# Later turns of the gated columns, earlier weight splits, and a later modulation sum in a two-block transformer kernel

## What was changed

1. In the feed-forward all turns of unit j now stand in the middle of unit j + 1, those of the last unit in the middle of the first down unit. ScalarE's copies of the turned columns move with them.
2. In the second unit of the query projection ScalarE splits the weights ahead of copying the first queries' turns.
3. Ahead of the latent norm's squares (ScalarE) and scaling (VectorE), both engines now split the first chunk of ("ctx", 2).
4. The modulation's fourth sum moves from the middle of ("w_in", 4) to behind it, and ScalarE's copy of it behind that unit's copies.

```diff
@@ tensor_program
             if j > 1:
                 tensor_ada_spread(k, pe, j - 2, 7)
-            if 1 <= j <= 4:
+            if 1 <= j <= 3:
                 tensor_ada_sum(k, pe, j - 1, 6)
         tensor_unit(k, pe, ("w_in", j), "w_in", middle)
+        if j == 4:
+            tensor_ada_sum(k, pe, 3, 6)
...
             if 1 <= j <= 8:
                 tensor_ada_sum(k, pe, 3 + j, 6)
-            if j % 2:
+            if j:
                 tensor_turn_hidden(k, pe, j - 1)
         tensor_unit(k, pe, ("gate_up", j), "ffn", earlier)
-        if j % 2 or j == k.D_FF // 256 - 1:
-            tensor_turn_hidden(k, pe, j)
+
+    def turn_last():
+        tensor_turn_hidden(k, pe, k.D_FF // 256 - 1)
     for n, r0 in enumerate(range(0, k.KF, k.KD)):
         for half in range(2):
-            tensor_unit(k, pe, ("down", r0, half), f"down{n}")
+            tensor_unit(k, pe, ("down", r0, half), f"down{n}", turn_last if r0 == half == 0 else None)
@@ scalar_program
         scalar_unit(k, act, ("w_in", j))
-        if 1 <= j <= 4:
+        if 1 <= j <= 3:
             scalar_ada(k, act, j - 1)
...
+        if j == 4:
+            scalar_ada(k, act, 3)
...
-    for j, (name, to) in enumerate((("queries_front_turn", k.qc_t[:, 0:4, :]), ("queries_back_turn", k.qc_t[:, 4:8, :]))):
-        scalar_unit(k, act, ("w_cq", j))
-        scalar_copies(k, act, ("w_cq", j), k.queries, j)
-        scalar_turned(k, act, name, to, 4)
+    scalar_unit(k, act, ("w_cq", 0))
+    scalar_copies(k, act, ("w_cq", 0), k.queries, 0)
+    scalar_unit(k, act, ("w_cq", 1))
+    scalar_turned(k, act, "queries_front_turn", k.qc_t[:, 0:4, :], 4)
+    scalar_copies(k, act, ("w_cq", 1), k.queries, 1)
+    scalar_turned(k, act, "queries_back_turn", k.qc_t[:, 4:8, :], 4)
...
-        if j % 2:
+        if j:
             scalar_hidden(k, act, j - 1)
...
-        if j % 2 or j == k.D_FF // 256 - 1:
-            scalar_hidden(k, act, j)
...
     scalar_unit(k, act, ("down", 0, 0), 2)
+    scalar_hidden(k, act, k.D_FF // 256 - 1)
@@ scalar_ctx
     scalar_unit(k, act, ("ctx", 1), 2)
+    scalar_unit(k, act, ("ctx", 2), 0, 1)
     act.wait_ge(S["x_final"], NT)
     scalar_norm(k, act, "lat", k.x_res, 10)
-    scalar_unit(k, act, ("ctx", 2), 0, 2)
+    scalar_unit(k, act, ("ctx", 2), 1, 2)
@@ vector_ctx
+    vector_unit(k, dve, ("ctx", 2), 0, 1)
     vector_scaled(k, dve, "lat", k.x_res, 10, [k.uses["ffn_turn", 3].filled])
-    vector_unit(k, dve, ("ctx", 2), 0, 2)
+    vector_unit(k, dve, ("ctx", 2), 1, 2)
```

## What the kernel has to compute

```python
def first_block(x, mem, ...):
    h = rms_norm(x, mix_norm_g)
    proj = h @ w_in                                   # 1024 -> 3072, six units of 512 columns
    ...                                               # two attentions, w_out, residual
    x = x + memory_cross_attention(x, mem, ...)       # q = rms_norm(x) @ w_cq, k, v from mem, softmax, @ w_co
    h = rms_norm(x, ffn_norm_g)
    x = x + (silu(h @ w_gate) * (h @ w_up)) @ w_down  # 1024 -> 2 x 2816 -> 1024
    return rms_norm(x, final_norm_g)

def second_block(x, c, ctx, c_ctx, w_ada, b_ada, ...):
    mod_lat = silu(c) @ w_ada + b_ada                 # the modulation: twelve sums of 512 columns
    mod_ctx = silu(c_ctx) @ w_ada + b_ada
    h_lat = rms_norm(x, g_pre_mix) * (1 + sc1) + sh1
    h_ctx = rms_norm(ctx, g_pre_mix) * (1 + csc1) + csh1
    y_lat = token_mixer(h_lat, h_ctx, w_in, ...)      # both h @ w_in: the units ("ctx", n) and ("lat", n)
    x = x + gt1 * rms_norm(y_lat, g_post_mix)
    return x + gt2 * rms_norm(moe_ffn(...), g_post_ffn)
```

## Where the time went without the edit

| | |
|---|---|
| median of 3 executions | 1394.75 us (1392.43 to 1399.56) |
| the profiled execution | 1393.41 us, its span 1391.7 us |
| TensorE matmul busy | 1306.4 us (94%) |
| VectorE busy | 543.8 us (39%) |
| ScalarE busy | 451.4 us (32%) |
| the chain that ended last | PE 87%; DVE 7%; ACT 3%; DMA 2%; issue 1% |
| mean granted TensorE clock | 0.977 |

### Profiler output for the unedited kernel

The page is one execution under the profiler, slowest core; times in us unless marked ns, Lnnn a source line. Parts: engine busy times, 40 slices in busy tenths (PEclk is TensorE's granted clock), DMA queues, the critical chain, the costliest instruction groups (busy, mean ns, idle before and its releaser), DMA issues.

```text
span 1391.7 us, 19361 instructions
## 1 busy us (share of the span) xinstructions
PE 1306.4 (94%) x7577; PEld 816.8 (59%) x7578; DVE 543.8 (39%) x943; ACT 451.4 (32%) x732; POOL 25.1 (2%) x60
## 2 busy tenths in 40 slices
PE   6999898899999999899998898999999999999996
PEld 4666576667677787678866545445444444454442
DVE  3425744365443545753556326122222222222222
ACT  3425533354544535464562012011111111111111
POOL 0000000010000000000000000000000000000000
PEclk9999999999999999999999998899999999999998
DMA  9873324255977556456520175399999999999990
GB/s 325 262 250 121 121 97 145 91 176 187 332 258 260 201 181 212 136 197 188 182 91 1 61 289 227 145 363 413 413 411 407 399 413 411 408 413 411 409 409 37
DMA packets 113389, 349.84 MB, mean 251 GB/s; under 512 B 6285, under 2 KB 33411, under 8 KB 105008
## 3 DMA queue, kind: packets, MB, share of 16 engines
q1 hardware_dynamic: 110920, 343.91, 66.1%
q10 hardware_dynamic: 2408, 5.11, 1.0%
HBM read 347.93 MB, written 1.07 MB: 251 GB/s over the span
## 4 chain that ended last, share of the span: by engine, by line
PE 87%; DVE 7%; ACT 3%; DMA 2%; issue 1%; ACTq 0%; POOL 0%; POOLq 0%; DVEq 0%; SPq 0%
PE bank L1360 16%; PE bank L850 10%; PE bank L852 10%; PE bank L851 10%; PE bank L1375 8%; PE bank L814 4%; PE bank L1383 3%; PE bank L1344 2%; PE bank L1175 2%; PE bank L1384 2%; PE bank L1345 2%; PE bank L880 2%; PE bank L830 1%; PE bank L1352 1%; PE bank L1232 1%
## 5 line engine op out<-in xcount | busy, mean ns | idle before, releaser
L2124 DVE TENSOR_TENSOR weights_low<-weights,ffn_split_weights_high 128x1024 fp32r<-128x1024 f32 x76 | 92.7, 1225 | 113.7 <-ACT ffn_split_weights_high L1633 113.7
L1360 PE MATMUL bank<-weights,mem_t 128*32 128x512 f32 (+1 forms) x992 | 113.2, 594 | 0.0
L1360 PE MATMUL bank<-work,mem_t 128*32 128x512 f32 (+1 forms) x992 | 113.2, 594 | 0.0
L1633 ACT ACTIVATE ffn_split_weights_high<-weights 128x1024 fp32r<-128x1024 f32 x76 | 80.2, 1058 | 91.7 <-PE bank L852 91.4
L2662 DVE TENSOR_TENSOR result_low<-bank,result 128x512 fp32r<-128x512 f32 x64 | 44.3, 692 | 126.0 <-ACT result L1939 126.0
L1916 ACT ACTIVATE work<-bank 128x256 f32<-128x256 f32 x32 | 12.3, 385 | 233.8 <-PE bank L1360 233.8
L2656 DVE SCALAR_TENSOR_TENSOR work<-work,small,bank 128x256 f32<-128x256 f32 x32 | 15.4, 481 | 176.5 <-ACT work L1916 176.5
L2124 DVE TENSOR_TENSOR weights_low<-weights,lat_split_weights_high 128x1024 fp32r<-128x1024 f32 x43 | 52.5, 1225 | 56.0 <-ACT lat_split_weights_high L1633 56.0
L1939 ACT ACTIVATE result<-bank 128x512 fp32r<-128x512 f32 x64 | 38.2, 597 | 109.6 <-PE bank L1375 109.6
L1360 PEld LDWEIGHTS bank<-work,mem_t 128*32 128x32 f32 (+1 forms) x992 | 31.9, 111 | 67.0 <-issue 66.8
L1360 PEld LDWEIGHTS bank<-weights,mem_t 128*32 128x32 f32 (+1 forms) x992 | 31.9, 111 | 67.0 <-issue 66.8
(11 more groups left out here) (400 smaller groups left out, 2400.0 us busy)
## 6 DMA issues: line engine op xcount, KB each, us to landing
work<-in_w_expert_gu SPq DMA_DIRECT2D x32, 2048.0 KB, 11.9
weights<-in_w_expert_gu SPq DMA_DIRECT2D x32, 2048.0 KB, 12.5
weights<-in_w_in SPq DMA_DIRECT2D x40, 1024.0 KB, 5.2
work<-in_w_expert_down SPq DMA_DIRECT2D x32, 1024.0 KB, 10.6
side_slot<-in_w_expert_down SPq DMA_DIRECT2D x32, 1024.0 KB, 8.7
side_slot<-in_w_ada SPq DMA_DIRECT2D x12, 2048.0 KB, 8.3
weights<-in_w_gate SPq DMA_DIRECT2D x22, 512.0 KB, 4.6
weights<-in_w_up SPq DMA_DIRECT2D x22, 512.0 KB, 5.5
```

Of the source, the lines that this page charges most:

```text
L1360: mm = e.matmul(k.bank[b][lo:hi, :], k.gathered[s][:, x, lo:hi], k.gu[s][:, own * k.KD + x, :], start=(x == 0), stop=(x == k.KD - 1))
L1633: act.e.activation(u.split.weights_high[:, chunk.at:chunk.at + STEP, :], k.slots[u.slot][:, c:c + STEP, :], ACT.Copy).then_inc(act.up(S["w ...
L2124: dve.e.tensor_tensor(low, k.slots[u.slot][:, c:c + STEP, :], high, ALU.subtract).then_inc(dve.up(S["weights_low"]), 1)
```

## Timing with the edit

Faster: a run takes 1.4% less time than it did.

| | before | after |
|---|---|---|
| median beside each other | 1393.59 us (1392.18 to 1399.56, 4 executions) | 1375.17 us (1374.08 to 1377.28, 4 executions) |
| the profiled execution | 1393.41 us, span 1391.7 us | 1375.18 us, span 1373.5 us |
| mean granted TensorE clock in it | 0.977 | 0.981 |

The ratio is 0.9857, with a 95% interval of 0.9839 to 0.9876: 1.4% faster, where 1.1% was forecast. The two medians lie 18.4 us apart; the ratio, taken on the 1394.75 us that the forecast started from, makes it 19.9 us and 1374.8 us.

What follows compares the result with a forecast made beforehand. TensorE was taken to bound the kernel at all four places, with 87% of the chain on it. Savings of 5.6 + 2.9 + 6.1 + 1.0 = 15.6 us took 1394.8 to 1379.2 us, range 1375.0 to 1386.0 us.

Steps and rivals of the forecast that it cites:

- the feed-forward's turns: Feed-forward: six turns waited 1.0 us each for VectorE's product; one chunk's 2.7 us of matmuls now covers this, winning 6.1 us.
- the modulation sum: Fourth sum: the 2.83 us wait for its weights and the slow-clock stretch after it both go, winning 5.6 us.
- the queries: Query projection: the split starts while TensorE is on the head, so the 2.94 us idle goes, winning 2.9 us.
- the context unit: First chunk 3.27 us sooner, third waits for VectorE behind gates; 2.3 us of idle comes back, 1.0 us counted.
- The rival: Feed-forward: copies of turned columns hold ScalarE, splits come late, low clock follows; 30 us more, about 1409 us; slower 0.03.

## Looking back

### Why the prediction was right in direction and short in size

The kernel went from 1393.59 to 1375.17 us, ratio 0.9857 (0.9839 to 0.9876). The forecast was 15.6 us less, 1379.2 us from 1394.8 us; the ratio makes that 1374.8 us, just beyond the fast end of the range, 1375.0 us. The kernel is faster because TensorE stands still less at four places: start times of the same work in the two traces give 7.7 us for the feed-forward's turns, 5.7 us for the modulation sum with the low clock behind it, 3.2 us for the queries and 1.1 us for the context unit, 17.7 us where the spans differ by 18.2 us. So the mechanism was right in all four; the forecast failed in the size of one term, and in taking the clock everywhere else as given.

**The feed-forward's turns, forecast 6.1 us, measured 7.7 us.** This is the step that was mis-sized, 1.6 of the 2.6 us by which the spans' difference exceeds the forecast. It took the six waits of 1.02 us from the list of waits as the whole cost. With the turns alone moved the kernel took 1386.2 us beside 1395.1 us, ratio 0.9943 (0.9927 to 0.996), and its trace gained 7.65 us between the first feed-forward chunk and the first context unit. A matmul of 512 columns is shown as 0.39 us long, but the next starts 0.23 us behind its start; the list counts a wait from the end of the 0.39 us. From the last matmul ahead of a turn to the first behind it was 1.80 us at the end of a unit and 0.58 us in the middle, a saving of 1.22 us, and 1.3 us where the turn joined a modulation sum. The Trainium skill, page "TensorE: Matmul & The Clock Gate", section "Step-by-step: what each phase is for", says that the draining of one matmul overlaps the filling of the next, and that an isolated one can't hide it; starts 0.23 us apart under a shown length of 0.39 us agree.

**The modulation sum, forecast 5.6 us, 5.66 us at its place in the two traces, but about 3 us in the kernel's time.** Before, TensorE stood 2.83 us for the weights, and the granted clock was at 0.50, the lower of its two levels (1.2 of 2.4 GHz), for the sum that followed; after, the unit took 14.50 us instead of 20.15 us at a granted clock of 1.00. For this pair of traces the reading was right, and nothing later took the gain back. But one execution does not give the price. With the sum alone moved the kernel took 1393.22 us beside 1395.1 us (ratio 0.9983, 0.9972 to 0.9994: 0.8 to 3.9 us), and with the sum alone put back the changed kernel took 1378.77 us against 1375.81 us. In three other traces with the sum in its old place the low stretch behind the wait was shorter and the unit took 18.37, 18.60 and 18.70 us, so 3.9 to 4.2 us at the place, 2.5 to 2.7 us of them idle. That the forecast matched the 5.66 us is in part luck: both come from the one trace in which the stretch was long. In the trace with the sum alone moved, a lead of 5.3 us also fell to 0.3 us within 190 us, at a lower granted clock (0.96 against 1.00 between 225 and 320 us); but a kernel with the same program up to there as the one before lost 3.9 us over the same stretch, so this is mostly how executions differ.

**The queries, forecast 2.9 us, measured 3.2 us.** The idle of 2.94 us vanished whole, with the same 0.2 us of overlap on top.

**The context unit, forecast 1.0 us, measured 1.1 us.** The idle of 3.27 us vanished, and 0.56 and 1.96 us stood ahead of the next two chunks, where 0.36 us had stood before, because VectorE had the latent norm's scaling in front of the second split and 3.9 us of operations on the forget gates in front of the third. With VectorE's split put ahead of those gates the wait of 1.96 us fell to 0.39 us, so its order was the cause, as forecast; 1.0 us of what that won reappeared as a longer wait of the latent head (5.2 us instead of 4.1 us).

**What the sum left out: the clock over the whole kernel.** The sum of 15.6 us had no term for it. Time times (1 - granted clock), as a mean over executions, is an upper bound of what the lower clock costs, called the clock's loss here. It falls from 35 to 36 us before to 27.5 to 28.4 us after; the long stretch behind the modulation sum accounts for 2.8 us of that, the short ones in the other traces for about 1.5 us. The three parts alone won 2.4, 5.4 and 8.0 us, 15.8 us together; the whole won about 20 us, in two sets of runs (0.9857 and 0.985), though the intervals leave room for a smaller difference. With the sum put back, so with the turns and splits only, the kernel won 18.6 us, where the traces put 12.0 us at the places of these parts; the clock's loss fell by 6.9 us, which fits the rest. That less idle time is what lifts the clock is not shown, and one run speaks against it: with VectorE's splits put ahead of the gates, and so with a wait less, the changed kernel took 1379.35 us, not 1375.17 us, and its clock's loss was 33.4 us. Which waits a low stretch follows is not settled either: two profiles of the same changed kernel had a granted clock of 1.00 and of 0.96 between 225 and 320 us. The page "TensorE: Matmul & The Clock Gate" of the Trainium skill, section "What's actually happening", says that the hardware's window of observation is free-running and is not reset when a kernel starts; that two executions of one program fell differently agrees with it, but no run here controlled it.

**The rival did not come.** It said that the copies of turned columns would hold ScalarE and delay the splits in the feed-forward. In the changed trace TensorE waits for nothing in the whole feed-forward; between 320 and 540 us it was busy 219.42 of 220 us, at a granted clock of 1.00, and the rest is the wait of 0.56 us in the context unit.

### What to carry to other kernels

Price a stop of TensorE from the start of the last matmul ahead of it to the start of the first behind it, against the same distance where nothing waits; the wait in brackets left out a fifth of it here (6.1 of 7.7 us). Put a job whose input comes late behind work that is ready, in a place where the stream is interrupted anyway. When an idle stretch goes, ask what the engine that fed it does next: VectorE's later work took back two thirds of the context unit's 3.3 us. Take the idle time of a stop from one trace, but what the lower clock behind it costs from several executions: the same wait came with 20.15 us in one trace and 18.4 to 18.7 us in three others.

### What the runs showed of the hardware that was not expected

The places of low clock differ between executions of one program, by about 3 us: three traces with the same program up to there were 8.33, 7.18 and 5.17 us ahead of the kernel before at the first head behind the cross-attention. At the first scores of the cross-attention they had been 8.34, 10.19 and 8.13 us ahead; the first kept its lead at a granted clock of 1.00, the other two lost 3.0 us each at 0.96. So one profile does not price a stretch at half clock, and a part tried alone can win less in time (2.4 us) than its trace shows at its place (5.66 us).
